# Other places for attention's side steps, another order of the closing products, and an earlier weighing of V

### Which function is being tuned?

```python
u = h * (1 + scale) + shift
q_a, kv_a, k_r, z_a, x_m, o_m, z_m = jnp.split(u @ w_in, SPLITS, axis=-1)
...
p = jax.nn.softmax(s.astype(jnp.float32) * scale, axis=-1)      # 2304 keys
att = jnp.einsum('bhqk,bkhd->bqhd', p, v)
...
c_new = a0[..., None, None] * c0 + jnp.einsum('bhs,bhsv,bhsd->bhvd', ws, v, k)
...
hb = layer_norm(sigmoid(o_m) * (h_f + flip_t(h_b))) * mh_g + skip * xc   # per head
y = jnp.concatenate([att * silu(z_a), hb * silu(z_m)], -1) @ w_out
h_new = layer_norm(ALPHA * h + gate * y) * ln_g + ln_b
```

### Which lines change?

`weigh(1)` moves to the place of `weigh(0)`, ahead of the square of the fourth projection. In attention nearly all side steps get other places `r` within a pass; the output products of a block stand one to a step (eight steps, one free), and the two products of Q's rotary part (`qr`) stand in two steps from pass 4 on. For the last four row tiles one of the two multiplies by gA moves from `res1` to `res2`. In the tail each row tile's eight products stand together, but for those of the first tile, whose last ones follow as soon as the last transposes have been placed. The last row tile's scale and bias are one VectorE operation instead of one on ScalarE and one on VectorE.

```diff
--- before.py
+++ after.py
@@ -810,11 +810,12 @@
 
             for what, n in plan():
                 if what == "state":
-                    if n + 1 < NC:
+                    if 1 <= n and n + 1 < NC:
                         weigh(n + 1)
                 elif what == "proj":
                     if n == 3:
                         weigh(0)
+                        weigh(1)
                     project(n)
                     if n == len(projA) + 2:
                         e.wait_ge(t_pj, len(projA))
@@ -1233,9 +1234,9 @@
         steps.append(("aux", len(aux)))
         aux.append((kind,) + k)
 
-    KV_AT = (1, 3, 5, 7, 8, 10, 11, 12, 15, 16)
+    KV_AT = (0, 2, 4, 6, 7, 9, 10, 12, 14, 15)
     SCALE_AT = {1: (5, 9, 13), 2: (5, 9, 13), 3: (4, 6)}
-    OUT_AT = {0: (4,), 1: (5,), 2: (6,), 3: (7,), 4: (0,), 5: (1, 2), 6: (3,)}
+    OUT_K = (4, 5, 6, 7, 0, 1, 2, 3)
     for g in range(18 * 16 + 2):
         P, r = g // 18, g % 18
         for i in ((0, 1), (), (2, 3, 4))[g] if g < 3 else ():
@@ -1250,41 +1251,42 @@
             continue
         if r == 0:
             steps.append(("mix1", P))
-        if r == 2 and P >= 1:
+        if r == 3 and P >= 1:
             add("mix", P - 1)
         if g == 286:
             add("mix", 15)
-        if r == 3:
+        if r == 4:
             steps.append(("mixs", P))
-        if r == 4 and P >= 1:
+        if r == 5 and P >= 1:
             add("y", P - 1)
-        if r in (6, 13) and P < 15:
-            add("qn" if r == 6 else "qr", P + 1)
+        if r == 12 and 3 <= P < 15:
+            steps.append(("qr0", len(aux)))
+        if r == 13 and P < 15:
+            add("qr", P + 1)
         if P < 3 and r in KV_AT:
             i = KV_AT.index(r)
             add("k" if i < 5 else "v", P + 1, i % 5)
-        if r == 9:
-            steps.append(("mix2", P))
-        if r == 11:
-            steps.append(("mix3", P))
-        if r == 14:
-            steps.append(("mix4", P))
+        for at, early, what in ((6, 11, "mix2"), (7, 13, "mix3"), (14, 17, "mix4")):
+            if r == (early if P < 3 else at):
+                steps.append((what, P))
         if r in SCALE_AT.get(P, ()):
             steps.append(("scale", 3 * (P - 1) + SCALE_AT[P].index(r)))
         if P == 3 and r == 8:
             steps.append(("row", 0))
-        if 3 <= P < 15 and r in (7, 12):
-            steps.append(("res1" if r == 7 else "res2", P - 3))
+        if 3 <= P < 15 and r in (8, 12):
+            steps.append(("res1" if r == 8 else "res2", P - 3))
         if P >= 8 and r == 15:
             steps.append(("res1" if P % 2 == 0 else "res2", 12 + (P - 8) // 2))
         if P >= 4:
             for hf in range(2):
-                for k in OUT_AT.get(r - 9 * hf, ()):
-                    steps.append(("op", (P - 4, hf, k)))
+                if 0 <= r - 9 * hf < 8:
+                    steps.append(("op", (P - 4, hf, OUT_K[r - 9 * hf])))
             if r in (8, 17):
                 steps.append(("oadd", (P - 4, r // 17)))
+        if r == 8 and P < 15:
+            add("qn", P + 1)
         if P >= 5:
-            for at, what in ((0, "ostat"), (1, "ors"), (5, "odev"), (11, "ofin")):
+            for at, what in ((0, "ostat"), (1, "ors"), (4, "odev"), (11, "ofin")):
                 if r == at:
                     steps.append((what, P - 5))
     P = 16
@@ -1294,14 +1296,21 @@
     steps.append(("ostat", 11))
     steps.append(("ors", 11))
     for hf in range(2):
-        steps.append(("tail", (1, hf, (4, 5, 6, 7, 0, 1, 2))))
-    for lt in range(2):
-        for hf in range(2):
-            steps.append(("tail", (lt, hf, (3,))))
-    for lt in (2, 3):
+        steps.append(("tail", (0, hf, (3,))))
+    for lt in (1, 2, 3):
         for hf in range(2):
             steps.append(("tail", (lt, hf, (4, 5, 6, 7, 0, 1, 2, 3))))
     ano = {k: i for i, k in enumerate(aux)}
+    gno3, xno, nx = {}, {}, 0
+    for what, n in steps:
+        if what == "res1":
+            xno[n] = nx
+            for hf in range(1 if n >= 12 else 2):
+                gno3[n, hf] = nx + 3 + hf
+            nx += 3 if n >= 12 else 4
+        elif what == "res2" and n >= 12:
+            nx += 1
+            gno3[n, 1] = nx
     last_b = max(i for i in range(len(aux)) if abank[i] == 1)
 
     d_wout, d_kn, t_out = sem("d_wout"), [sem("d_kn%d" % i) for i in range(3)], sem("t_out")
@@ -1331,7 +1340,6 @@
         return rows_d[i:i + 1, :].rearrange("o (c n) -> o c n", n=n).partition_broadcast(128)
 
     rno = {j: i for i, j in enumerate(n for what, n in steps if what == "res2")}
-    xno = {j: 4 * i for i, j in enumerate(n for what, n in steps if what == "res1")}
 
     with nc.Block() as block:
         @block.sync
@@ -1443,19 +1451,23 @@
 
             def residual(j, part):
                 if part == 1:
+                    first = 1 if j >= 12 else 2
                     e.wait_ge(d_res[j], 32)
                     e.wait_ge(d_gA, 16)
                     e.wait_ge(v_nmr, 2)
                     for hf in range(2):
                         eng.tensor_scalar(out=H[j][hf], in0=H[j][hf], scalar1=rsa[:, j + 2:j + 3], scalar2=nmr[:, j + 2:j + 3],
                                           op0=ALU.mult, op1=ALU.add).then_inc(p_x, 1)
-                    for hf in range(2):
+                    for hf in range(first):
                         e.wait_ge(p_x, xno[j] + 1 + hf)
                         eng.tensor_tensor(out=H[j][hf], in0=H[j][hf], in1=in_halves(gA)[hf], op=ALU.mult).then_inc(p_x, 1)
                 else:
+                    if j >= 12:
+                        e.wait_ge(p_x, xno[j] + 2)
+                        eng.tensor_tensor(out=H[j][1], in0=H[j][1], in1=in_halves(gA)[1], op=ALU.mult).then_inc(p_x, 1)
                     e.wait_ge(p_row, 1)
                     for hf in range(2):
-                        e.wait_ge(p_x, xno[j] + 3 + hf)
+                        e.wait_ge(p_x, gno3[j, hf])
                         eng.tensor_tensor(out=H[j][hf], in0=H[j][hf], in1=in_halves(brow)[hf], op=ALU.add).then_inc(p_res, 1)
 
             for what, n in steps:
@@ -1504,7 +1516,7 @@
         def _(eng):
             e = Eng(eng)
 
-            def auxiliary(i):
+            def auxiliary(i, part=None):
                 kind = aux[i][0]
                 bk = AUX[abank[i]]
                 if before[i] >= 0:
@@ -1535,8 +1547,10 @@
                     for k in range(4):
                         e.wait_ge(d_wq[k], 32)
                     e.wait_ge(p_wq, 8)
-                    for c in range(2):
+                    for c in (0, 1) if part is None else (part,):
                         m = eng.matmul(bk, lhsT=wq[:, c, hp, lo:lo + 128], rhs=qnT[:, c, qs], start=(c == 0), stop=(c == 1))
+                    if part == 0:
+                        return
                 m.then_inc(t_aux, 1)
 
             def score(g):
@@ -1582,8 +1596,10 @@
                 return m
 
             for what, n in steps:
-                if what == "aux":
-                    auxiliary(n)
+                if what == "qr0":
+                    auxiliary(n, 0)
+                elif what == "aux":
+                    auxiliary(n, 1 if aux[n][0] == "qr" and aux[n][1] >= 4 else None)
                 elif what == "score":
                     score(n)
                 elif what == "pv":
@@ -1645,10 +1661,6 @@
             eng.activation(out=rs, in_=rs, func=AF.Ln, bias=LN_EPS).then_inc(a_rso, 1)
             e.wait_ge(a_rso, 13)
             eng.activation(out=rs, in_=rs, func=AF.Exp, scale=-0.5).then_inc(a_rso, 1)
-            e.wait_ge(a_rso, 14)
-            for hf in range(2):
-                e.wait_ge(v_devt, 4 + hf)
-                eng.activation(out=H[15][hf], in_=H[15][hf], func=AF.Copy, scale=rs).then_inc(a_sc[hf], 1)
 
         @block.vector
         def _(eng):
@@ -1781,8 +1793,10 @@
                     eng.scalar_tensor_tensor(out=H[j][hf], in0=fold(OBANK[lt][hf]), scalar=mvt[lt][:, 0:1], in1=in_halves(lng)[hf],
                                              op0=ALU.subtract, op1=ALU.mult).then_inc(v_devt, 1)
             for hf in range(2):
-                e.wait_ge(a_sc[hf], 4)
-                eng.tensor_tensor(out=quarters(H[15][hf]), in0=quarters(H[15][hf]), in1=lnb_half(hf), op=ALU.add).then_inc(v_xo, 1)
+                e.wait_ge(a_rso, 14)
+                e.wait_ge(v_devt, 4 + hf)
+                eng.scalar_tensor_tensor(out=quarters(H[15][hf]), in0=quarters(H[15][hf]), scalar=mvt[3][:, 1:2], in1=lnb_half(hf),
+                                         op0=ALU.mult, op1=ALU.add).then_inc(v_xo, 1)
     sa.close()
     swo.close()
     es.close()
```

### What does the profiler show before the change?

One profiled execution on the slowest core, in us unless ns is written; L12 is line 12 of the kernel. 1 busy time (PEld: TensorE's weight loads), 2 busy tenths in 40 slices (PEclk: granted clock), 3 DMA queues, 4 the chain that ended last, 5 costly groups with the idle time before them and its releaser, 6 DMA issues.

```text
span 656.6 us, 16404 instructions; the slowest of 8 cores (653.2 to 656.6 us)
## 1 busy us (share of the span) xinstructions
PE 538.5 (82%) x5433; PEld 328.0 (50%) x5527; DVE 460.1 (70%) x1261; ACT 447.7 (68%) x643; POOL 339.8 (52%) x414
## 2 busy tenths in 40 slices
PE   0337699868788999999778888999999999999991
PEld 0334445634344555555455555555555555555540
DVE  2746663427877647778788864777778878888767
ACT  1212464634656645666687989999999899998944
POOL 5000460043425531311316569678779898998847
PEclk9999699979989999999998999999999999999996
DMA  8996657094006950000570033022151122211014
GB/s 190 187 143 193 190 74 112 2 60 38 1 2 118 76 69 2 1 1 1 106 197 2 1 92 88 19 66 65 35 146 50 65 66 98 66 57 41 3 34 160
DMA packets 39282, 47.90 MB, mean 73 GB/s; under 512 B 9856, under 2 KB 31360, under 8 KB 39008
## 3 DMA queue, kind: packets, MB, share of 16 engines
q0 software_dynamic: 15872, 14.14, 18.0%
q1 hardware_dynamic: 23328, 32.71, 16.8%
HBM read 50.37 MB, written 8.39 MB: 90 GB/s over the span
## 4 chain that ended last, share of the span: by engine, by line
PE 26%; ACT 9%; DVE 8%; issue 6%; POOL 2%; DVEq 0%; ACTq 0%; POOLq 0%
PE pair L1554 12%; ACT PT L1625 9%; PE pair L1572 5%; PE pair L1580 5%; PE pair L1539 2%; DVE xh L1730 1%; DVE Kn L1669 1%; DVE Kn L1670 1%; PE pair L1519 1%; DVE Ot L1710 1%; DVE VA L1674 1%; POOL wout L1442 1%; DVE st6o L1776 1%; PE pair L1515 0%; PE pair L1568 0%
## 5 line engine op out<-in xcount | busy, mean ns | idle before, releaser
L1625 ACT ACTIVATE PT<-pair 128x1024 bf16<-128x1024 f32 x288 | 281.0, 1021 | 27.8 <-PE pair L1554 23.5
L1572 PEld LDWEIGHTS pair<-VA,PT 128*128 128x128 bf16 x2304 | 108.3, 97 | 65.8 <-issue 2.0
L1554 PE MATMUL pair<-Q,Kn 128*128 128x512 bf16 x414 | 125.2, 380 | 12.1 <-ACT PT L1625 9.5
L1572 PE MATMUL pair<-VA,PT 128*128 128x65 bf16 x2304 | 116.8, 193 | 1.3 <-ACT PT L1625 0.6
L782 POOL TENSOR_TENSOR Vw<-Vtm,wt 128x516 bf16<-128x516 bf16 x36 | 38.0, 1060 | 69.9 <-PE pair L933 65.7
L1580 PE MATMUL pair<-wout,ycatT 128*128 128x512 bf16 x217 | 70.6, 379 | 2.8 <-DVE uT L1747 0.7
L1554 PEld LDWEIGHTS pair<-Q,Kn 128*128 128x128 bf16 x432 | 34.4, 97 | 36.5 <-issue 18.3
L1011 ACT ACTIVATE Cs<-Cst,Et 128x129 bf16<-128x129 f32 x128 | 40.8, 394 | 10.9 <-DVE Cst L1121 10.9
L1554 PE MATMUL pair<-Q,Kh 128*128 128x512 bf16 x140 | 41.7, 378 | 4.3 <-ACT PT L1625 3.2
L311 PE MATMUL pair<-uT,rope 128*128 128x512 bf16 (+1 forms) x156 | 35.5, 392 | 11.8 <-DVE uT L520 11.3
L1121 DVE SCALAR_TENSOR_TENSOR Cst<-Cst,Et,pair 128x129 f32<-128x129 f32 x136 | 38.0, 342 | 7.2 <-PE pair L923 7.2
(11 more groups left out here) (286 smaller groups left out, 1186.9 us busy)
## 6 DMA issues: line engine op xcount, KB each, us to landing
ycatT<-w_ada POOLq DMA_DIRECT2D x4, 1024.0 KB, 27.9
extra<-x SPq DMA_DIRECT2D x6, 512.0 KB, 8.0
Kh<-x SPq DMA_DIRECT2D x6, 512.0 KB, 10.3
uT<-x SPq DMA_DIRECT2D x12, 256.0 KB, 3.9
out<-uT SPq DMA_DIRECT2D x12, 256.0 KB, 2.5
xcT<-x SPq DMA_DIRECT2D x10, 256.0 KB, 3.4
out<-xcT SPq DMA_DIRECT2D x10, 256.0 KB, 2.4
qnT<-x SPq DMA_DIRECT2D x4, 512.0 KB, 4.0
```

Source lines behind the costliest of these rows:

```text
L1554: m = eng.matmul(SC[g % 2][:, 512 * k:512 * k + 512], lhsT=KA[hp][a][:, kt * 128:kt * 128 + 128], rhs=Qp[P % 2][a][:], start=True, stop=True)
L1572: m = eng.matmul(ACC[a][:, t, 0:65], lhsT=PT[g % 3][:, k, 128 * t:128 * t + 128], rhs=VA[:, kt, 2 * hp + a, 0:65], start=False, stop=(kt = ...
L1625: eng.activation(out=PT[n % 3][:].rearrange("p k t -> p (k t)"), in_=SC[n % 2][:], func=AF.Exp, scale=ATT_SCALE).then_inc(a_exp, 1)
```

### How long did it take before?

| | before |
|---|---|
| median of 3 runs | 658.56 us |
| profiled execution | 658.11 us, span 656.6 us |
| PE busy | 538.5 us (82%) |
| DVE (VectorE) busy | 460.1 us (70%) |
| ACT (ScalarE) busy | 447.7 us (68%) |
| POOL (GpSimd) busy | 339.8 us (52%) |
| exponentials of attention | first starts at 319.9 us, last at 627.6 us; 281.0 us busy, 27.8 us idle ahead of them |

### Did it help?

The edit cost 2.3% of the run time.

The changed kernel took 675.55 us (median of 4 runs, 674.58 to 712.82) against 659.13 us before: its time is 1.0231 times the time before, 95% interval 1.0202 to 1.026. The highest run of each kernel fell in a state in which one half of the chip has a lower clock, and is left out of the ratio. The forecast was 651 us.

What follows compares the result with a forecast made beforehand. Attention was taken as held by three engines in turn: ScalarE with VectorE close early, ScalarE and TensorE later. Gains of 4 + 1.5 + 1 + 1 = 7.5 us gave 651 us, range 644.5 to 657.5 us.

Steps and rivals of the forecast that it cites:

- The change adds no work there: In attention, the change was taken to add no work, only to spread VectorE's copies, norms and output products over the pass.
- 1.5 us to be gained from pass 4 on: Later attention passes: at most 1.07 us in each 20 is left to TensorE; gain taken as 1.5 us in total.
- 4 us from the first three passes: First three attention passes: spreading VectorE's bunched copies lets ScalarE fill more; about 6 us possible, 4 us taken.
- 1 us from weighing V earlier: Scans: removes TensorE's 4.2 us wait for a weighted V, but first latent squares come 1 us later; net gain 1 us.
- 1 us from the tail: Tail: VectorE's closing adds begin near 633.2, not 635.82; GpSimd takes over the end near 652.0, leaving 1 of 2.6 us.
- The other side: Attention: GpSimd's norms and VectorE's passes collide, 0.3 us more per pass over 16, giving 662 us; slower by over 2%: 2%.

### Why was the prediction wrong?

The main cause of the slowdown is the order of work on GpSimd. Two steps of the norm of the mixer's output, mix2 (VectorE's statistics) and mix3 (two operations of GpSimd on four numbers per partition), were moved forward from pass 3 on, and a third two-input operation was put ahead of the two additions in the residual work of the last four row tiles. GpSimd's two-input operations on the residual rows now run at the same time as VectorE's SBUF operations, and the two engines hold each other up. ofin, the last scale and bias of a finished row tile, lengthened most, from 0.80 to 1.77 us each on core 0. xh, the normalisation of the mixer's output, stands just ahead of the operation that empties the bank of the output products; its four operations went from 3.06 to 4.65 us at the end of pass 9. VectorE's busy time went from 460.1 to 495.5 us. TensorE then waited 18.5 us in attention on core 0 for that bank (6.6 + 6.1 + 5.8 us in its waits, 2.0 us before). Moving only mix2 and mix3 in the old kernel cost 25 us; putting only them back in the changed kernel brought its time from 1.0231 to 1.0094 times the old one; putting the split of the residual work back as well brought it to 0.9993 times; and making GpSimd's residual operations narrow (8 of each 256 columns) with every place kept brought the changed kernel from 675.55 to 647.06 us.

This explains attention, 11.4 of the 16.4 us that the slowest core lost in the profiled execution. Another 4.2 us were lost in front of attention, on that core and not on core 0; the profile shows a wait of 5.5 us there whose releaser it calls remote, and its cause stays open.

The Trainium skill, "SBUF — State Buffer", section "Who interferes with whom", says that a VectorE instruction with two SBUF inputs contends with a GpSimd instruction that reads the SBUF. By that rule, ofin (two SBUF tensors) suffers and the operations that read a PSUM bank do not; the trace agrees, 800 to 1768 ns against 277 to 277 ns for the division from PSUM. xh has one SBUF tensor only; that it lengthens beside GpSimd is read from the traces.

Point by point:

- "The change adds no work there", with 1.5 us to be gained from pass 4 on. This is the step that failed. No instruction is added, but how long those last that read only the SBUF depends on what the other engine does at that moment. On core 0 the stretch from pass 4 to the last exponential took 240.6 us instead of 225.0: 15.6 us lost where a gain of 1.5 us was forecast.
- 4 us from the first three passes, because the copies are spread. Right in sign and nearly in size: on core 0 passes 0 to 2 took 60.0 us instead of 63.0, and passes 0 to 3 gained 3.2 us. Which of the moves in these passes gave it was not tried by itself.
- 1 us from weighing V earlier. It gave 3.9 us up to attention on core 0, and the wait for the weighted V is gone. On the slowest core it gave nothing: core 6 of the changed kernel starts attention 4.2 us later than before. Alone in the old kernel, the weighing made the median core 3.1 us faster (653.9 to 650.8 us) and the slowest 1.5 us slower (656.1 to 657.6 us); the time was 1.0023 times the old one. The step missed that the time is that of the slowest of 8 cores: an earlier reader of the rotary tables (cosines and sines) finds them landed on most cores, and waits up to 6.9 us on another, where 2.3 us is usual.
- 1 us from the tail, because the end was taken to be VectorE's and to pass to GpSimd. VectorE did begin 2.5 us earlier. But the end hung on GpSimd before too: the last stores are issued behind it, in both kernels the slowest core's span ends 4.8 us after its last operation, and before the change VectorE's last two results lay ready about 0.5 us when their stores were issued. So VectorE's earlier start could give nothing. From the last exponential to the end it was 0.8 us more on the slowest core and 0.9 us more on core 0 (29.1 to 30.0 us). GpSimd's last two operations took 1.71 us each instead of 1.26, beside VectorE's fused last operation, which reads two SBUF tensors as the one before it did, but now runs beside GpSimd's from start to end: 1.73 us instead of 0.91. This is read from the trace, and was not tried by itself. It looks like the same collision once more.
- The other side was named, GpSimd's norms and VectorE's passes in each other's way at the pass boundaries, but at 0.3 us a pass and with a chance of 2% for slower by over 2%. TensorE's longest halts in attention on core 0 were 3.8 us.

The trace before could have told it. In the last pass on its slowest core, ofin's two operations already took 2.63 us beside two of GpSimd's additions, where one pass earlier they had taken 0.74 us each; and the shortest of the 64 operations of xh took 333 ns, the median one 342 and the longest 1372 ns. The prediction asked only where each engine had room, and not whether an operation has two lengths in one trace and what runs beside the long ones.

### What carries over to other kernels?

Before moving side work, look for operations of one form with two lengths in the trace, find what ran beside the long ones, and place by those pairs rather than by each engine's free time: a wait of GpSimd may be what keeps it out of VectorE's way. A program whose time is that of the slowest of 8 cores gains from an earlier step only if that step's own loads come earlier too; compare the median core with the slowest in each run. Two edits of places that each look free are best timed apart, since here the loss hid a gain on the median core of 5 us (654.3 to 649.2 us with mix2, mix3 and the residual's split left as they were and all the rest changed).

### What did the runs show of the hardware?

- GpSimd's 128x512 f32 multiplications and additions of two SBUF tensors lasted 1.27 us undisturbed and 1.71 us beside VectorE's operations with two SBUF tensors; VectorE's lasted 0.75 and 1.75 us. Both lose. The Trainium skill, "SBUF — State Buffer", section "Who interferes with whom", calls the shared pair of ports an exclusive lock, held for the whole instruction, the other engine fully blocked; 1.75 us is 0.75 and 1.00 more, 1.71 us is 1.27 and 0.44 more, which agrees with taking turns.
- VectorE's tensor_scalar from f32 to bf16, which has one SBUF tensor and two scalars per partition, also went from 1.11 us for four to 4.65 us for four, 1.16 us each. On core 0 at the end of pass 9 each of the four ended 0.08 us behind one of GpSimd's, so it looks as if each waited for one of them. GpSimd's kept their 1.27 us: here VectorE alone lost.
- A halt of TensorE of 3.76 us was followed by score products at 1.2 GHz (1.06 us for two instead of 0.59): the granted clock was 0.50 of full from 510 to 513 us, and 0.91 in the mean from 500 to 520 us of that core.
- With the weighing early, the wait for the rotary tables came on other cores in each kernel's profiled execution, on one to three of the eight. It was between 2.8 and 8.0 us where it came (2.3 us is the wait for TensorE at the same place without it), for transfers issued at the same place in the program.
